# ScalarE's function tables loaded by hand, ahead of use, in a transformer stack on one core

## The chip, the core and the metric

The kernel runs on one core of a Trainium2 chip. A core has five engines that run side by side and meet only through semaphores: TensorE (PE in the profile; its weight loads are a row of their own, PEld), VectorE (DVE), ScalarE (ACT), GpSimd (POOL) and SyncE (SP, which here only starts transfers). The metric is the device time of one execution in microseconds.

## The reference, cut to what matters

Two blocks run one after the other on a sequence of 512 positions with 1024 channels, in fp32. Every norm is `x * rsqrt(mean(x*x) + 1e-6) * gain`.

- The first block projects the normed input to three mixers (gated linear attention, which needs exp, log and silu; sliding-window attention, exp; pooling), weighs their outputs with three sigmoid gates, multiplies by `w_out`, and adds a normed result to `x`. Then a feed-forward with a causal convolution of width 3 over positions: `up = h @ w_up`, each channel convolved over three positions, `gelu(gate) * val @ w_down` (the tanh form of gelu).
- The second block has attention with a forget gate (exp, log), a feed-forward with `silu(gate) * val`, latent attention (exp), a second feed-forward with silu, and a last norm.

Each of the three feed-forwards has 2816 hidden channels: 22 tiles of 128 for the gate half and 22 for the value half.

## The kernel before, in words

Activations lie transposed, channels on the 128 partitions and the 512 positions along the free axis, so an activation of 1024 channels is 8 tiles of 128x512. All weights come as 200 chunks of up to 128x2048 fp32 in the order of use. A chunk passes four engines: SP loads it into `RAW` (two slots); ScalarE copies it into the rounded format as `WHI` (`hi`, L821 to 827); GpSimd subtracts, `WLO = RAW - WHI` (L385), reading both from SBUF; then TensorE takes three matmuls per weight tile (L395 to 397: high by high, high by low, low by high). `hi` for chunk c+1 waits until TensorE is done with chunk c-1, whose slot it takes; it stands in ScalarE's program before the work on the results of chunk c.

Each engine has a program written out by hand with its waits; the order within an engine is that of the code. `stream` (L839) is ScalarE's loop over a stage's chunks: all turns but the last are a loop on the device (`Fori`), the last is written out behind it, because its last cast has the width of the next stage.

The stages are mix, merge, wout, up0, down0, foxf, foxv, foxp, foxo, up1, down1, ckv, dq, mlap, mlao, up2 and down2. In an up stage a chunk holds one gate tile and one value tile; 22 chunks, 11 turns of two, 10 of them in the loop. For chunk q the work goes like this:

- TensorE makes two groups of 24 matmuls, gate and value, into two PSUM banks. A group waits until VectorE has drained the group before the last.
- VectorE drains each group, `U = ps * RSTD` (L1188, one input in PSUM); adds the two remaining taps of the convolution with four instructions on `CV` (L1191); multiplies gate and value (L1188, `CV<-CV`); and writes `ACTH` (L1448) and `ACTL` (L1449, two inputs in SBUF). Only then comes the drain of chunk q+1.
- ScalarE waits for `ACTL` of chunk q-1, makes the first tap of both halves (L1009), waits for the gate half's convolution and applies the function (L1012, gelu or silu), and goes on to the cast of chunk q+2.

The down stage waits for all 22 `ACTL`. A norm's root (`root`, L860) is Ln (L864) and Exp (L866) on the sum of squares that TensorE has summed over partitions (`stats`, L428).

ScalarE can only apply a function of the table set that is loaded. In the kernel before no load is in the program; the compiler puts them in, and the profile shows them as ACT_TABLE_LOAD with the line of the instruction that they precede.

Of the kernel before, what the change touches and what calls it, by code (L numbers as in the profile page):

```python
# [96 lines left out]
def on_chip_model(nc, xT, weights, params, consts, masks16, masks8, gate_up, pool_w, rope, resets, outT):  # L97
    with ExitStack() as ctx:
# [208 lines left out]
        def par(name, at=0, n=1):  # L307
            return PAR[:, bass.ds(PARAM[name] + at, n)]

        def con(name, n=1, at=0):  # L310
            return CON[:, CONST[name] + at:CONST[name] + at + n]
# [3 lines left out]
        def tile(t, j):  # L315

            return t[:, bass.ds(j, 1), :].rearrange("p a n -> p (a n)")
# [502 lines left out]
        def _(act):  # L820
            def hi(c, slot, visit, cols, freed=None):  # L821

                act.wait_ge(w_in[slot], (visit + 1) * 16)
                if freed is not None:

                    act.wait_ge(lin_done, freed)
                act.activation(WHI[:, slot, 0:cols], RAW[:, slot, 0:cols], ACT.Copy).then_inc(w_hi, 1)  # L827

            def apart():


                act.sem_inc(waited, 1)

            def next_of(stage):

                at = ORDER.index(stage) + 1
                return STAGES[ORDER[at]][4] if at < len(ORDER) else None

            def stream(stage, turns, groups, body, last_freed=None):  # L839


                first, g0, _, n, cols = STAGES[stage]
                per, total = len(groups), None
                assert turns * per == n

                def one(i, k, width):
                    if width is not None:
                        c = first + k + 1
                        hi(i * per + c, c % 2, i * (per // 2) + c // 2 if per % 2 == 0 else (i * per + c) // 2, width,
                           i * (GROUPS[stage] // turns) + (g0 + groups[k]))  # L850
                    body(i, k)

                if turns > 1:
                    with act.Fori(0, turns - 1) as i:
                        for k in range(per):
                            one(i, k, cols)
                for k in range(per):
                    one(turns - 1, k, cols if k < per - 1 else next_of(stage))

            def root(site, n, target):  # L860

                at = STAT_AT[site]
                act.wait_ge(stat_done, at + 1)
                act.activation(target[:, :], ps[:, 7, :], ACT.Ln, bias=con("eps"), scale=1.0 / n).then_inc(ln_done, 1)  # L864
                act.wait_ge(ln_done, at + 1)
                act.activation(target[:, :], target[:, :], ACT.Exp, scale=-0.5).then_inc(rstd_done, 1)  # L866

            def square(j, slot, source, site):

                act.wait_ge(sumsq, j + (SQ_AT[site] + 1))  # L870
                apart()
                act.activation(SQ[:, slot, :], source, ACT.Square).then_inc(sq_done, 1)  # L872

            def h_tile(j, slot, gain, site, squares=True):

                apart()
                act.activation(tile(HH, j), tile(X, j), ACT.Copy, scale=par(gain, j)).then_inc(h_hi, 1)
                if squares:
                    square(j, slot, tile(X, j), site)

            def each_tile(body, n=KD):
                with act.Fori(0, n // 2) as i:
                    for k in range(2):
                        body(i * 2 + k, k)

            act.wait_ge(par_in, 16 * 7)
            act.wait_ge(x_in, 16)
            for j in range(KD):
# [6 lines left out]
            def cast(c):  # L895

                done = 2 * (c - 1) - (c - 2 >= 7)
                hi(c, c % 2, c // 2, SLOT if c < 12 else next_of("mix"), done)
# [37 lines left out]

            act.wait_ge(drained, 2 + 23)
            act.activation(FT[:, F_R:F_R + 4, :], FT[:, F_R:F_R + 4, :], ACT.Silu).then_inc(g_silu, 1)
            cast(12)
            def head_square(h):  # L940
                act.wait_ge(g_o, h + 1)
                if h >= 2:

                    act.wait_ge(g_ss, h - 1)
                act.activation(SQ[:, h % 2, :], ps[:, 2 + h, :], ACT.Square).then_inc(g_sq, 1)
# [33 lines left out]
            def gate(i, k):  # L979
                act.wait_ge(drained, i * 12 + (e0 + 2 * k + 3))  # L980
                act.activation(G[:, k % 2, :], Z[:, k % 2, :], ACT.Sigmoid).then_inc(gated, 1)

            stream("merge", KD // 2, (0, 2, 4, 6, 8, 10), gate)
            e0 = STAGES["wout"][2]

            def fb_squares(i, k):
# [4 lines left out]

            stream("wout", 2, (0, 2), fb_squares)
            root("mixpost", D, RSTD)
            each_tile(lambda j, k: (act.wait_ge(x_done, j + 1), h_tile(j, k, "ffnpre0", "ffnpre0")))
            root("ffnpre0", D, RSTD)

            def ffn(f, down_body):
                e0 = STAGES[f"up{f}"][2]
                func = ACT.Gelu_apprx_tanh if f == 0 else ACT.Silu

                def taps(i, k):
                    q = i * 2 + k

                    act.wait_ge(acts, q + (KF * f + 1))
                    for m in range(2):
                        at = q * 8 + 4 * m
                        act.wait_ge(drained, q * 2 + (e0 + m + 3))
                        apart()
                        act.activation(CV[:, m, :], U[:, m, 2:2 + T], ACT.Identity, bias=par(f"conv{f}", at + 3),  # L1009
                                       scale=par(f"conv{f}", at + 2)).then_inc(tap, 1)  # L1010
                    act.wait_ge(conv_done, q + (KF * f + 1))
                    act.activation(CV[:, 0, :], CV[:, 0, :], func).then_inc(act_done, 1)  # L1012

                stream(f"up{f}", KF // 2, (0, 2), taps)
                stream(f"down{f}", 4, (0, 1, 2, 3), down_body)

            def x_tiles(stage, gain, site):
# [16 lines left out]
            def fb_squares_2(i, k):  # L1034
                if k % 2:
                    j = i * 2 + k // 2
                    act.wait_ge(drained, i * 2 + (e0 + k // 2 + 3))
                    square(j, k // 2, tile(FB, j), "ffnpost")

            ffn(0, fb_squares_2)  # L1040
            root("ffnpost", D, RSTD)
            each_tile(lambda j, k: (act.wait_ge(x_done, j + (KD + 1)), h_tile(j, k, "fox", "fox")))
            root("fox", D, RSTD)

# [32 lines left out]
            def fox_pair(turn_, r, width, last=False):  # L1077
                p = turn_ * 2 + r
                if width is not None:

                    c = first + r + 2
                    hi(p + (first + 2), c % 2, turn_ + c // 2, width, p * 2 + (g0 + 2))
                if not last:
                    stage_values(p + 1, 1 - r)
                for h in range(2):
                    softmax_exp(p * 2 + h, h, 2 + 3 * h, FP[:, h, :])
                for h in range(2):
                    copy_turned(p * 2 + h, 2 + 3 * h, FPT[:, h, :])
                act.wait_ge(a_o, p * 2 + 2)
                apart()  # L1090
                act.activation(tile(FOH, p), ps[:, 2, :], ACT.Copy).then_inc(a_hi, 1)
# [8 lines left out]
                fox_pair(i, 1, SLOT)  # L1100
            fox_pair(FOX_H // 4 - 1, 0, next_of("foxp"))
            fox_pair(FOX_H // 4 - 1, 1, None, True)
            e0 = STAGES["foxo"][2]

            def out_tiles(i, k):
# [6 lines left out]
            root("ffnpre1", D, RSTD)  # L1112
            ffn(1, x_tiles("down1", "kvin", "kvin"))
            root("kvin", D, RSTD)

            def latent_tiles(source, target, gain, e, n):
                for j in range(n):
# [6 lines left out]
            latent_tiles(CKV, LH, "kvn", STAGES["ckv"][2], LORA_K)  # L1124
            hi(c + 2, (c + 2) % 2, (c + 2) // 2, SLOT, g0 + 2)
            root("kvn", LORA_K * P, RSTDK)
            for j in range(KD):

                if j == 0:
                    act.wait_ge(lin_done, g0 + 3)  # L1130
                act.activation(HH[:, j, :], X[:, j, :], ACT.Copy, scale=par("mla", j)).then_inc(h_hi, 1)
# [11 lines left out]
            def mla_head(p, odd, width):  # L1143
                n = p * 2 + odd
                if width is not None:

                    c = first + 2 + odd
                    hi(n + (first + 2), c % 2, p + c // 2, width, p * 8 + (g0 + (8 if odd else 5)))
                softmax_exp(n + FOX_H, odd, 2 + 3 * odd, MP[:, :])
                copy_turned(n + FOX_H, 2 + 3 * odd, MPT[:, :])  # L1150
                act.wait_ge(a_o, n + (FOX_H + 1))
                apart()
                act.activation(tile(MOH, n), ps[:, 2 + 3 * odd, :], ACT.Copy).then_inc(a_hi, 1)
# [5 lines left out]
                mla_head(p, 1, SLOT)  # L1159
            mla_head(MLA_H // 2 - 1, 0, next_of("mlap"))  # L1160
            mla_head(MLA_H // 2 - 1, 1, None)
            e0 = STAGES["mlao"][2]

            def out_tiles_2(i, k):
# [662 lines left out]
```

## Time and profile before

| | |
|---|---|
| device time, 3 runs | 2683.84, 2687.25 (median), 2687.91 us |
| profiled execution: span | 2686.7 us |
| TensorE busy | 2392.4 us, 89% of the span |
| VectorE busy | 1050.9 us, 39% |
| ScalarE busy | 921.8 us, 34% |
| GpSimd busy | 837.1 us, 31% |
| mean granted TensorE clock | 0.936 |
| chain of waits that ended last, by engine | PE 86%, DVE 6%, issue 4%, ACT 3%, POOL 1% |

The profile is of one execution; the span runs from its first to its last instruction, and the profile gives no time of that execution beside it. It is 0.55 us below the median of the runs. Busy time is the union of an engine's instructions. Matmuls overlap in the pipe, so that one of 0.39 us may follow the one before by 0.23 us. "issue" in a wait stands for time in which the profile shows no releaser.

### The profile page before, as it was taken

Reading aid. Unit: us, or ns where it says so; the run is one execution under the profiler, and the core shown is the slowest. Engines: PE = TensorE matmul, PEld = TensorE weight load, DVE = VectorE, ACT = ScalarE, POOL = GpSimd, SP = SyncE. Lnnn points to the kernel's source line nnn. Section 1 sums busy time; section 2 is a strip of 40 time slices with the busy share of each in tenths; the row PEclk is TensorE's granted clock in tenths of the full one; section 3 lists DMA queues with packets and bytes.
Section 4 is the critical chain, followed back from the end, with each engine's and each line's share of the span. In section 5 each row is a group of like instructions: output and inputs, shape, how many; then the busy total and the mean of one; then the engine's idle time right before and its main releaser. Section 6 shows DMA issues by size and latency. Waiting matters only on the chain.

```text
span 2686.7 us, 30214 instructions
## 1 busy us (share of the span) xinstructions
PE 2392.4 (89%) x10784; PEld 1868.6 (70%) x10784; DVE 1050.9 (39%) x1590; ACT 921.8 (34%) x1194; POOL 837.1 (31%) x204
## 2 busy tenths in 40 slices
PE   4997459986999897799899998989999999999897
PEld 3885338874788685766578886866766767788685
DVE  3551233344455502445435554123333321455501
ACT  3223222223544322344444442243232222544321
POOL 2320004432344342322134443342222223344342
PEclk9996569998999998899999999988999999999998
DMA  3110002231222222111022221222111112222221
GB/s 142 65 58 23 0 12 94 94 109 47 78 94 94 74 86 82 64 62 47 32 79 94 94 94 65 96 97 79 47 47 56 53 47 94 78 94 94 74 87 73
DMA packets 30175, 194.68 MB, mean 72 GB/s; under 512 B 3361, under 2 KB 3505, under 8 KB 13617
## 3 DMA queue, kind: packets, MB, share of 16 engines
q1 hardware_dynamic: 30128, 194.06, 20.3%
q8 instruction: 30, 0.49, 0.1%
q14 instruction: 17, 0.13, 0.0%
HBM read 191.95 MB, written 2.10 MB: 72 GB/s over the span
## 4 chain that ended last, share of the span: by engine, by line
PE 86%; DVE 6%; issue 4%; ACT 3%; POOL 1%; DVEq 0%; ACTq 0%; POOLq 0%
PE ps L395 23%; PE ps L396 22%; PE ps L397 22%; PE ps L657 5%; PE ps L680 3%; PE ps L420 1%; PE ps L422 1%; PE ps L421 1%; PE ps L671 1%; PE ps L489 1%; PE ps L428 1%; POOL WLO L385 1%; ACT SP L963 1%; PE ps L548 1%; PE ps L659 1%
## 5 line engine op out<-in xcount | busy, mean ns | idle before, releaser
L385 POOL TENSOR_TENSOR WLO<-RAW,WHI 128x2048 fp32r<-128x2048 f32 (+2 forms) x200 | 836.9, 4185 | 1820.3 <-ACT WHI L827 1820.3
L395 PE MATMUL ps<-HH,WHI 128*128 128x512 f32 x1600 | 640.0, 400 | 14.3 <-DVE HL L1191 9.5
L396 PE MATMUL ps<-HL,WHI 128*128 128x512 f32 x1600 | 629.4, 393 | 0.0
L397 PE MATMUL ps<-HH,WLO 128*128 128x512 f32 x1600 | 628.7, 393 | 0.0
L827 ACT ACTIVATE WHI<-RAW 128x2048 fp32r<-128x2048 f32 (+2 forms) x200 | 344.9, 1725 | 269.5 <-PE ps L397 206.2
L395 PEld LDWEIGHTS ps<-HH,WHI 128*128 128x128 f32 x1600 | 304.6, 190 | 98.1 <-issue 27.1
L396 PEld LDWEIGHTS ps<-HL,WHI 128*128 128x128 f32 x1600 | 304.8, 190 | 65.0 <-issue 2.6
L397 PEld LDWEIGHTS ps<-HH,WLO 128*128 128x128 f32 x1600 | 304.0, 190 | 65.0
L395 PE MATMUL ps<-ACTH,WHI 128*128 128x512 f32 x528 | 212.3, 402 | 27.3 <-DVE ACTL L1449 27.3
L1009 ACT ACTIVATE CV<-U,PAR 128x512 f32<-128x512 f32 x132 | 107.8, 817 | 367.1 <-DVE U L1188 367.1
L396 PE MATMUL ps<-ACTL,WHI 128*128 128x512 f32 x528 | 211.5, 400 | 0.0
L397 PE MATMUL ps<-ACTH,WLO 128*128 128x512 f32 x528 | 211.3, 400 | 0.0
L1188 DVE TENSOR_TENSOR U<-ps,RSTD 128x512 f32<-128x512 f32 x132 | 90.8, 688 | 299.4 <-PE ps L397 299.2
L1191 DVE SCALAR_TENSOR_TENSOR CV<-U,PAR,CV 128x512 f32<-128x512 f32 x264 | 192.0, 748 | 20.1 <-ACT CV L1009 1.0
L1476 DVE TENSOR_TENSOR X<-X,ps 128x512 f32 x32 | 22.0, 687 | 305.7 <-PE ps L397 305.7
L395 PEld LDWEIGHTS ps<-ACTH,WHI 128*128 128x128 f32 x528 | 101.1, 191 | 52.8 <-issue 28.5
L396 PEld LDWEIGHTS ps<-ACTL,WHI 128*128 128x128 f32 x528 | 101.1, 191 | 24.4
L397 PEld LDWEIGHTS ps<-ACTH,WLO 128*128 128x128 f32 x528 | 100.9, 191 | 24.6
L428 PE MATMUL ps<-SUMSQ,CON 128*128 128x512 f32 x22 | 20.1, 1010 | 108.8 <-DVE SUMSQ L1204 108.8
L1508 DVE TENSOR_REDUCE NM<-ps 128x1 f32<-128x512 f32 (+3 forms) x128 | 58.4, 488 | 73.4 <-PE ps L659 73.4
L428 PEld LDWEIGHTS ps<-SUMSQ,CON 128*128 128x128 f32 x22 | 4.9, 271 | 114.7 <-DVE SUMSQ L1204 73.0
L872 ACT ACTIVATE SQ<-X 128x512 f32 (+1 forms) x56 | 34.8, 621 | 144.2 <-DVE X L1476 138.6
(252 smaller groups left out, 3287.4 us busy)
## 6 DMA issues: line engine op xcount, KB each, us to landing
RAW<-weights SPq DMA_DIRECT2D x127, 1024.0 KB, 4.8
RAW<-weights SPq DMA_DIRECT2D x48, 704.0 KB, 4.0
RAW<-weights SPq DMA_DIRECT2D x24, 768.0 KB, 4.1
X<-xT SPq DMA_DIRECT2D x1, 2048.0 KB, 10.1
outT<-X SPq DMA_DIRECT2D x1, 2048.0 KB, 6.3
RESET<-resets SPq DMA_DIRECT2D x1, 512.0 KB, 10.6
RAW<-weights SPq DMA_DIRECT2D x1, 512.0 KB, 3.6
CS<-rope SPq DMA_DIRECT2D x1, 512.0 KB, 4.2
```

The source lines that it names most:

```text
L385: pool.tensor_tensor(WLO[:, slot, 0:cols], RAW[:, slot, 0:cols], WHI[:, slot, 0:cols].bitcast(F32), ALU.subtract).then_inc(w_lo, 1)
L395: pe.matmul(out, wh, hh, start=first, stop=False)
L396: pe.matmul(out, wh, hl, start=False, stop=False)
L397: return pe.matmul(out, wl, hh, start=False, stop=last)
L428: pe.matmul(ps[:, 7, :], ones, SUMSQ[:, :], start=True, stop=True).then_inc(stat_done, 1)
L657: pe.matmul(ps[:, B + bank, col:col + length], q_[:, i * P:(i + 1) * P], k_[:, 0:length], start=m == 0, stop=False)
L680: mm = pe.matmul(out[:, j * P:T], values(j), turned[:, bank * T + col:bank * T + col + length], start=j == 0, stop=j == NT - 1)
L827: act.activation(WHI[:, slot, 0:cols], RAW[:, slot, 0:cols], ACT.Copy).then_inc(w_hi, 1)
L1009: act.activation(CV[:, m, :], U[:, m, 2:2 + T], ACT.Identity, bias=par(f"conv{f}", at + 3), scale=par(f"conv{f}", at + 2)).then_inc(tap, 1)
L1188: return dve.tensor_tensor(out, a, b, ALU.mult)
L1191: return dve.scalar_tensor_tensor(out, a, scalar, b, op0, op1)
L1508: last = dve.tensor_reduce(NM[:, r, i:i + 1], ps[:, B + bank, col:col + length], AX.X, ALU.max, negate=True)
```

## The change

A helper `table(name)` loads a named table set at the place where it stands in ScalarE's program. It is called with `natural_log` at the start of the program, behind the Silu of the mix stage, behind the merge stage, behind the roots mixpost, ffnpost, kvin and kvn, behind each up stage, and behind the stages foxp and mlap; with `sigmoid_and_others` ahead of the merge stage; and with gelu's or silu's set ahead of each up stage. These are 16 loads in one execution. Nothing else differs.

```
+            def table(name):
+                act.preload_act_table_set(name)
+
+            table("natural_log")
             act.wait_ge(par_in, 16 * 7)
             act.wait_ge(x_in, 16)
...
             act.activation(FT[:, F_R:F_R + 4, :], FT[:, F_R:F_R + 4, :], ACT.Silu).then_inc(g_silu, 1)
+            table("natural_log")
             cast(12)
...
+            table("sigmoid_and_others")
             stream("merge", KD // 2, (0, 2, 4, 6, 8, 10), gate)
+            table("natural_log")
...
             stream("wout", 2, (0, 2), fb_squares)
             root("mixpost", D, RSTD)
+            table("natural_log")
...
             def ffn(f, down_body):
...
+                table("gelu_apprx_tanh_and_others" if f == 0 else "silu_and_others")
                 stream(f"up{f}", KF // 2, (0, 2), taps)
+                table("natural_log")
                 stream(f"down{f}", 4, (0, 1, 2, 3), down_body)
...
             root("ffnpost", D, RSTD)
+            table("natural_log")
...
             fox_pair(FOX_H // 4 - 1, 1, None, True)
+            table("natural_log")
             e0 = STAGES["foxo"][2]
...
             root("kvin", D, RSTD)
+            table("natural_log")
...
             root("kvn", LORA_K * P, RSTDK)
+            table("natural_log")
             for j in range(KD):
...
             mla_head(MLA_H // 2 - 1, 1, None)
+            table("natural_log")
             e0 = STAGES["mlao"][2]
```

## Rows read from the trace of the kernel before

**Rows 1.** The groups by line and form, ScalarE: table loads, and what waits behind them.

```profile
L827 ACT ACT_TABLE_LOAD x36 | 46.2, 1283 | 0.7
...
L1012 ACT ACT_TABLE_LOAD x30 | 38.5, 1283 | 0.5
...
L864 ACT ACTIVATE RSTD<-ps,CON 128x512 f32<-128x512 f32 x10 | 6.9, 687 | 15.5 <-PE ps L428 15.5
```

**Rows 2.** Waits of TensorE's weight loads, 690 to 920 us: sum, times, longest.

```profile
PEld ps L395 <- issue: 4.9, 10, 0.5
PEld ps L395 <- DVE U L1188: 0.4, 1, 0.4
```

**Rows 3.** The timeline of ScalarE in one iteration of up0: start us, us, what, idle before.

```profile
791.03 1.28 ACT L827 ACT_TABLE_LOAD   x1
...
800.75 1.28 ACT L1012 ACT_TABLE_LOAD   x1
```

**Rows 4.** The timeline of GpSimd, up0.

```profile
705.58 4.61 POOL L385 TENSOR_TENSOR WLO<-RAW,WHI 128x2048 fp32r<-128x2048 f32 x1 [6.61 <-ACT WHI L827]
...
804.56 4.89 POOL L385 TENSOR_TENSOR WLO<-RAW,WHI 128x2048 fp32r<-128x2048 f32 x1 [5.63 <-ACT WHI L827]
...
903.83 4.86 POOL L385 TENSOR_TENSOR WLO<-RAW,WHI 128x2048 fp32r<-128x2048 f32 x1 [5.63 <-ACT WHI L827]
...
925.36 3.37 POOL L385 TENSOR_TENSOR WLO<-RAW,WHI 128x1408 fp32r<-128x1408 f32 x1 [7.33 <-ACT WHI L827]
```

**Rows 5.** The timeline of VectorE in up0: inside the loop, then the last two chunks.

```profile
804.30 0.69 DVE L1449 TENSOR_TENSOR ACTL<-CV,ACTH 128x512 f32 x1
...
899.63 3.20 DVE L1191 SCALAR_TENSOR_TENSOR CV<-U,PAR,CV 128x512 f32<-128x512 f32 x4
...
903.79 0.43 DVE L1448 TENSOR_SCALAR ACTH<-CV 128x512 f32 x1
904.34 4.89 DVE L1449 TENSOR_TENSOR ACTL<-CV,ACTH 128x512 f32 x1
909.16 1.44 DVE L1188 TENSOR_TENSOR U<-ps,RSTD 128x512 f32<-128x512 f32 x2
910.92 3.21 DVE L1191 SCALAR_TENSOR_TENSOR CV<-U,PAR,CV 128x512 f32<-128x512 f32 x4 [0.33 <-ACT CV L1009]
...
925.87 3.14 DVE L1448 TENSOR_SCALAR ACTH<-CV 128x512 f32 x1
929.13 0.69 DVE L1449 TENSOR_TENSOR ACTL<-CV,ACTH 128x512 f32 x1
```

**Rows 6.** The timeline of ScalarE over the last two chunks of up0, and after down0.

```profile
901.85 1.90 ACT L827 ACTIVATE WHI<-RAW 128x2048 fp32r<-128x2048 f32 x1
...
923.92 1.36 ACT L827 ACTIVATE WHI<-RAW 128x1408 fp32r<-128x1408 f32 x1
...
1066.10 0.72 ACT L877 ACTIVATE HH<-X,PAR  x1 [2.88 <-DVE X L1462]
```

**Rows 7.** The timeline of TensorE at two chunk starts and at the start of down0.

```profile
710.31 0.49 PE L395 MATMUL ps<-HH,WHI 128*128 128x512 f32 x1
...
909.89 0.50 PE L395 MATMUL ps<-HH,WHI 128*128 128x512 f32 x1
...
930.16 0.79 PE L395 MATMUL ps<-ACTH,WHI 128*128 128x512 f32 x1 [9.10 <-DVE ACTL L1449]
```

**Rows 8.** The chain of waits that ended last, in order of time: start us, us, what.

```profile
2536.66 3.15 DVE ACTH L1448
```

**Rows 9.** The groups by line of ScalarE, seven iterations of the mlap loop.

```profile
L827 ACT ACTIVATE WHI<-RAW 128x2048 fp32r<-128x2048 f32 x15 | 28.5, 1902 | 9.7 <-PE ps L422 9.7
```

**Rows 10.** The timeline of ScalarE at the start of the program.

```profile
15.88 1.28 ACT L877 ACT_TABLE_LOAD   x1 [15.88 <-DMA RESET<-resets]
```

**Rows 11.** The timelines of ScalarE and VectorE behind the root kvn.

```profile
1801.86 4.99 ACT L1131 ACTIVATE HH<-X,PAR 128x512 fp32r<-128x512 f32 x8
...
1803.74 5.39 DVE L1191 SCALAR_TENSOR_TENSOR HL<-X,PAR,HH 128x512 fp32r<-128x512 f32 x8
```

More of the change, by code:

```diff
@@ L884, in each_tile, with table @@
                         body(i * 2 + k, k)
+            def table(name):
+                act.preload_act_table_set(name)
+            table("natural_log")
             act.wait_ge(par_in, 16 * 7)
@@ L938, in _ @@
             act.activation(FT[:, F_R:F_R + 4, :], FT[:, F_R:F_R + 4, :], ACT.Silu).then_inc(g_silu, 1)
+            table("natural_log")
             cast(12)
@@ L981, in gate @@
                 act.activation(G[:, k % 2, :], Z[:, k % 2, :], ACT.Sigmoid).then_inc(gated, 1)
+            table("sigmoid_and_others")
             stream("merge", KD // 2, (0, 2, 4, 6, 8, 10), gate)
+            table("natural_log")
             e0 = STAGES["wout"][2]
@@ L993, in _ @@
             root("mixpost", D, RSTD)
+            table("natural_log")
             each_tile(lambda j, k: (act.wait_ge(x_done, j + 1), h_tile(j, k, "ffnpre0", "ffnpre0")))
@@ L1012, in taps @@
                     act.activation(CV[:, 0, :], CV[:, 0, :], func).then_inc(act_done, 1)
+                table("gelu_apprx_tanh_and_others" if f == 0 else "silu_and_others")
                 stream(f"up{f}", KF // 2, (0, 2), taps)
+                table("natural_log")
                 stream(f"down{f}", 4, (0, 1, 2, 3), down_body)
@@ L1041, in _ @@
             root("ffnpost", D, RSTD)
+            table("natural_log")
             each_tile(lambda j, k: (act.wait_ge(x_done, j + (KD + 1)), h_tile(j, k, "fox", "fox")))
@@ L1102, in _ @@
             fox_pair(FOX_H // 4 - 1, 1, None, True)
+            table("natural_log")
             e0 = STAGES["foxo"][2]
@@ L1114, in _ @@
             root("kvin", D, RSTD)
+            table("natural_log")
             def latent_tiles(source, target, gain, e, n):
@@ L1126, in _ @@
             root("kvn", LORA_K * P, RSTDK)
+            table("natural_log")
             for j in range(KD):
@@ L1161, in _ @@
             mla_head(MLA_H // 2 - 1, 1, None)
+            table("natural_log")
             e0 = STAGES["mlao"][2]
```

## The prediction

> **What bounds the kernel now.** I read the shares of busy time first, and TensorE is busy for 89% of the span, so a change on ScalarE counts only where TensorE waits for it. The second view is the groups of ScalarE by line and form [rows 1]. The compiler's loads stand there with 1283 ns each. 66 of them are at two lines, 36 at the cast (L827) and 30 at the feed-forward's function (L1012). The timeline shows where: in each of the 10 loop turns of an up stage one load precedes the first cast of the turn and one the first function [rows 3]; the last turn, outside the loop, has none. Third, the waits of TensorE's weight loads over up0 [rows 2]: 10 times, 0.5 us each, 4.9 us in all. The profile names no releaser, but the rows do: GpSimd's subtraction that begins at 705.58 ends at 710.19 [rows 4], and the first matmul of the next chunk starts at 710.31 [rows 7]. So a load delays a cast, the cast the subtraction, and that TensorE, once per turn. Fourth, the chain of waits [rows 8]: ahead of a down stage it passes through an ACTH of 3.15 us, an instruction that takes 0.43 elsewhere [rows 5].
>
> **What a load costs beside its own time.** That last row is the key. GpSimd's subtraction and VectorE's instructions on SBUF shut each other out. In the loop ACTL starts at 804.30, just ahead of the subtraction at 804.56, and takes 0.69; the subtraction takes 4.89 in place of 4.61 [rows 4, 5]. In the turn without loads ACTH starts at 903.79 and the subtraction at 903.83; the subtraction gets in when ACTH is done, and ACTL, ready at 904.34, takes 4.89 [rows 4, 5]. The two drains queue behind it on VectorE: the first begins at 909.16, and the next chunk's first matmul waits for it and starts at 909.89 [rows 5, 7]. This is the one wait that the profile puts down to VectorE's U [rows 2]. The load is thus also a delay by which VectorE passes ahead of GpSimd.
>
> **The change part by part.** I count in the profiled execution (2686.7 us) and add the 0.55 us by which the median lies above it.
>
> *The loads inside the up loops go.* With gelu's or silu's set loaded ahead, the state on entry is that at the end of a turn. Where that holds now, no turn has a load: the seven mlap turns enter with Exp's set and have none among their groups; their casts are in rows 9. So 60 loads leave the three up loops, and six of the same kind the merge loop, where TensorE does not wait for them (taken at 0; at most six times 1.28).
>
> Now every chunk is like the one at 899.63. From the first convolution instruction to the first drain of the next chunk it is 909.16 - 899.63 = 9.53 us; from that drain to the next convolution, through the drain, the tap and its wait, 910.92 - 909.16 = 1.76 [rows 5]. The ring VectorE, ScalarE, GpSimd, VectorE therefore takes 11.29 us a chunk. It repeats itself: the function follows the second convolution instruction and the cast the function, so each subtraction again begins just behind ACTH. TensorE's part is shorter and waits. At present, from the chunk that starts at 710.31 to that at 909.89, 18 chunks take 199.58 us, 11.09 each [rows 7]. The loop thus loses its TensorE stall of 0.5 us every second chunk and gets a smaller one at every chunk: 0.20 us more per chunk, times 20, +4.0 us per feed-forward, +12.1 in all. The bounds are the case without collision (-4.9 each) and the one in which ACTH itself is shut out (+10.2 each, below).
>
> *The load behind an up stage.* Now the last subtraction starts at 925.36, half a microsecond ahead of ACTH at 925.87, which takes 3.14 [rows 4, 5]; ACTL follows at 929.13, and TensorE, idle for 9.1 us, starts at 930.16 [rows 7]. With the load of 1.28 (and about 0.1 that the cast now gains by overlapping the function), the cast at 923.92 [rows 6] and the subtraction come 1.37 later, at 926.73. ACTH then runs from 925.87 in 0.43, ACTL from 926.42 (0.55 later, as 903.79 to 904.34), 0.3 ahead of GpSimd. Gain 3.14 - 0.43 = 2.7 us, three times: -8.1. The delayed subtraction serves the second chunk of down; the first takes TensorE 33 matmuls, over 7 us, which covers it. Bounds: 0, if GpSimd still comes first, and -2.7.
>
> *The first load* moves from 15.88, where it stands between the landing of the inputs and the first work [rows 10], to the idle time before. All behind it shifts, up to a wait for the first weights: between 0 and -1.28. I take -1.2.
>
> *Ln's loads ahead of the roots.* After its load each of ten roots still waits for TensorE, 15.5 us together [rows 1], so these loads are hidden and their going gives nothing. The ones put behind mixpost and ffnpost fall into a wait: behind ffnpost's, HH waits 2.88 us for VectorE's X [rows 6], more than 1.28. The one behind kvn does not: eight HH (4.99 us from 1801.86) feed eight HL (from 1803.74), for which TensorE waits [rows 11]. HH comes 1.4 later; the first HH is done 0.7 after its start, at 1803.97, and HL can start at about 1804.1. Cost 0.35, bounds 0 and 1.28.
>
> *The other loads by hand* (behind the Silu, merge, kvin, foxp and mlap) delay a cast by up to 1.28. The cast feeds a chunk that TensorE wants only after the one before, ten microseconds of matmuls; I take 0, bounds 0 and 1.28 each. The loads ahead of merge and the up stages stand where the compiler's stand now: 0. What GpSimd's later starts do to VectorE there I take as nothing, because VectorE waits for TensorE at those places.
>
> Sum: +12.1 - 8.1 - 1.2 + 0.35 = +3.1 us, 2689.8 in the profile's time, **2690 us** as a median. About 0.2% (5.4 us) is what a measurement of this kernel can tell from no change, so the forecast is no change.
>
> **The rivals.**
>
> *No collision: the loops gain.* If ACTL gets in ahead of GpSimd at every chunk, as it does at 804.30 [rows 5], TensorE's stalls go: 3 x -4.9 - 8.1 - 1.2 + 0.35 = -23.7, 2663.6 us. For it: all loop turns now run so. Against it: they do with the loads, and the one turn without them does not.
>
> *The change does not take the loads out of the loops.* If the compiler treats a loop's body by itself, the loops stay as they are: -8.1 - 1.2 + 0.35 = -9, 2678 us. Against it are the mlap turns [rows 9]. The Trainium skill (ScalarE activation tables: per-element evaluation and per-set limits, section Table sets in the compiler and the runtime) says that loads are placed per block by the longest run, which would speak for this rival. The trace does not bear the rule out: it would give one load per up turn, and there are two.
>
> *GpSimd first: slower.* Between ACTH and the subtraction there are only 0.04 us. If without loads the subtraction starts ahead of ACTH, ACTH is shut out too, as at 925.87 [rows 5]. The subtraction then ends at about 4.15 + 4.61 = 8.8 us after the convolution's start, ACTH 0.28 later (929.01 after 928.73), ACTL takes another 0.12 + 0.69, and the drain begins at 9.85 in place of 9.53. The ring is 11.6 us; 60 x 0.51 = +30.7, in all +22, 2709 us. It decides from 0.04 us of earlier start. The Trainium skill (SBUF, State Buffer, section on its two separate sides) states that whichever of the two starts first holds the shared port pair for its whole instruction, and the rows at 925.36 and 925.87 agree.
>
> **How the numbers follow.** Forecast 0.58, no collision 0.14, loads stay 0.12, GpSimd first 0.12, something else 0.04. The forecast's own range is 2684 to 2697: 0.1 us in the ring is 6 us in 60 chunks, and the gain behind the up stages may be smaller. The range of 0.8 takes in the loads that stay and most of no collision: 2661 to 2700. Faster: 0.14 + 0.12 and 0.07 of the forecast's share, 0.33. Slower: 0.12, 0.16 of that share and 0.01, 0.29. Same: 0.38.
>
> **What would show it.** Some 40 loads are left, none inside the up and merge loops. In an up loop ACTL takes 4.9 us at each chunk, the subtractions start 11.29 us apart, and TensorE's waits are put down to U and come at every chunk. Ahead of each down stage ACTH takes 0.43 and the chain loses its 3.15. The first cast comes a microsecond earlier. I am wrong if ACTL stays at 0.69 inside the loops, if loads remain there, or if ACTH is the one that waits.

## The result, and the profile after

The changed kernel takes 2697.7 us (median of 5 runs, 2695.57 to 2699.73) against 2687.08 us for the kernel before on the same chip (5 runs, 2678.3 to 2687.91). The ratio is 1.0047, 95% interval 1.0035 to 1.006: slower by 10.6 us, twice what a measurement can tell from no change. The profiled execution spans 2695.7 us against 2686.7.

Where the 9.0 us are can be read from the timeline of TensorE. From the last matmul group of a norm's statistics (L428) ahead of an up stage to the first matmul on `ACTH` the three up stages took 256.5, 255.4 and 260.8 us before and take 262.7, 260.6 and 266.4 now: +17.0. The rest of the program is 8.0 us shorter, 2.2 of it ahead of the first statistics and 2.2 between these and the statistics mixpost; no other stretch differs by more than 1.1. Little of this is shown to come from the change: the first load accounts for 1.28 of it, and the same stretches are 14.0 us shorter in e1 below, whose edit does not touch them.

ScalarE's groups by form, table loads alone: L888 is the helper.

```profile
L888 ACT ACT_TABLE_LOAD x16 | 20.5, 1283 | 1.0 <-PEq L1835 0.7
L866 ACT ACT_TABLE_LOAD x11 | 14.1, 1283 | 0.2
L962 ACT ACT_TABLE_LOAD x4 | 5.1, 1283 | 0.1
L960 ACT ACT_TABLE_LOAD x3 | 3.8, 1283 | 7.6 <-DVE YL L1382 7.6
L827 ACT ACT_TABLE_LOAD x3 | 3.8, 1283 | 0.1
```

With four lines of one load each there are 41, where there were 104. Of the 36 ahead of casts [rows 1] three are left, in the loop of foxp, and of the 30 ahead of the function none. Less work on ScalarE, and yet a slower kernel. The waits of TensorE's weight loads over up0, 690 to 920 us, say who took the place of the loads:

```profile
PEld ps L395 <- DVE U L1204: 15.5, 20, 1.0
```

Before, ten waits without a releaser and one on U, 5.3 us in all [rows 2]; now twenty, all on VectorE's drain (its line is now L1204). The timeline of VectorE in the loop of up0 (start, duration, what) shows why the drain is late:

```profile
758.26 0.43 DVE L1464 TENSOR_SCALAR ACTH<-CV 128x512 f32 x1
758.81 4.89 DVE L1465 TENSOR_TENSOR ACTL<-CV,ACTH 128x512 f32 x1
763.62 1.28 DVE L1204 TENSOR_TENSOR U<-ps,RSTD 128x512 f32<-128x512 f32 x2
765.66 3.21 DVE L1207 SCALAR_TENSOR_TENSOR CV<-U,PAR,CV 128x512 f32<-128x512 f32 x4 [0.76 <-ACT CV L1018]
...
769.83 0.43 DVE L1464 TENSOR_SCALAR ACTH<-CV 128x512 f32 x1
770.38 4.88 DVE L1465 TENSOR_TENSOR ACTL<-CV,ACTH 128x512 f32 x1
```

`ACTL`, 0.69 us inside the loop before [rows 5], takes 4.9 at every chunk (in 60 of the 66 over the three up stages; before in 3). The timeline of GpSimd in the same stretch holds the partner:

```profile
758.29 4.86 POOL L385 TENSOR_TENSOR WLO<-RAW,WHI 128x2048 fp32r<-128x2048 f32 x1 [6.65 <-ACT WHI L827]
769.86 4.85 POOL L385 TENSOR_TENSOR WLO<-RAW,WHI 128x2048 fp32r<-128x2048 f32 x1 [6.72 <-ACT WHI L827]
781.37 4.86 POOL L385 TENSOR_TENSOR WLO<-RAW,WHI 128x2048 fp32r<-128x2048 f32 x1 [6.65 <-ACT WHI L827]
```

Each subtraction starts 0.03 us behind `ACTH`, gets in when that is done, and `ACTL`, ready 0.52 us later, waits it out. The subtractions are 11.57 and 11.51 us apart; the chunk took 11.09 before [rows 7]. ScalarE's timeline has the part of this ring that was longer than forecast:

```profile
764.68 1.52 ACT L1018 ACTIVATE CV<-U,PAR 128x512 f32<-128x512 f32 x2 [6.47 <-DVE U L1204]
767.34 0.63 ACT L1021 ACTIVATE CV<-CV 128x512 f32<-128x512 f32 x1 [1.14 <-DVE CV L1207]
767.88 1.90 ACT L827 ACTIVATE WHI<-RAW 128x2048 fp32r<-128x2048 f32 x1
```

The first drain of the pair ends at 764.30 (its timeline row one by one: 0.68 from 763.62), and the tap starts 0.38 later. From drain to convolution are 765.66 - 763.62 = 2.04 us, not 1.76.

Behind the up stage the change gives what it was to give. VectorE's last two instructions of up0, and TensorE's first of down0:

```profile
930.36 0.43 DVE L1464 TENSOR_SCALAR ACTH<-CV 128x512 f32 x1
930.91 0.69 DVE L1465 TENSOR_TENSOR ACTL<-CV,ACTH 128x512 f32 x1
```

```profile
931.93 0.79 PE L395 MATMUL ps<-ACTH,WHI 128*128 128x512 f32 x1 [6.38 <-DVE ACTL L1465]
```

`ACTH` is down from 3.14 to 0.43 us and TensorE's gap from 9.10 to 6.38 [rows 5, 7]. At the start of the program ScalarE's load stands in the idle time:

```profile
0.74 1.28 ACT L888 ACT_TABLE_LOAD   x1 [0.74 <-PEq L1835]
14.86 0.72 ACT L877 ACTIVATE HH<-X,PAR 128x512 fp32r<-128x512 f32 x1 [12.83 <-DMA RESET<-resets]
```

### The profile page after: what moved, and what is told of

It reads as the page before. It is cut to its first block, busy times and chain, and to the rows that moved or that the text cites. A ratio compares the mean times of both kernels' runs of the same rounds, so it can differ in the third digit from the quotient of the medians.

```text
span 2695.7 us, 30151 instructions
## 1 busy us (share of the span) xinstructions
PE 2392.8 (89%) x10784; PEld 1860.3 (69%) x10784; DVE 1282.1 (48%) x1590; ACT 832.4 (31%) x1131; POOL 842.6 (31%) x204
## 4 chain that ended last, share of the span: by engine, by line
PE 61%; issue 16%; DVE 15%; ACT 4%; DVEq 2%; POOL 1%; ACTq 0%; POOLq 0%
PE ps L395 15%; PE ps L396 14%; PE ps L397 14%; DVE CV L1207 5%; PE ps L657 5%; PE ps L680 3%; ACT CV L1018 2%; DVE U L1204 2%; DVE CV L1204 2%; PE ps L420 1%; PE ps L422 1%; PE ps L421 1%; PE ps L671 1%; DVE ACTH L1464 1%; PE ps L489 1%
## 5 line engine op out<-in xcount | busy, mean ns | idle before, releaser
L1465 DVE TENSOR_TENSOR ACTL<-CV,ACTH 128x512 f32 x66 | 297.4, 4506 | 8.1
L1018 ACT ACTIVATE CV<-U,PAR 128x512 f32<-128x512 f32 x132 | 101.3, 810 | 427.6 <-DVE U L1204 427.6
L428 PE MATMUL ps<-SUMSQ,CON 128*128 128x512 f32 x22 | 17.0, 863 | 106.6 <-DVE SUMSQ L1220 106.6
L1204 DVE TENSOR_TENSOR U<-ps,RSTD 128x512 f32<-128x512 f32 x132 | 85.1, 678 | 44.8 <-PE ps L397 44.6
L428 PEld LDWEIGHTS ps<-SUMSQ,CON 128*128 128x128 f32 x22 | 4.2, 236 | 112.5 <-DVE SUMSQ L1220 73.0
```

The source lines that it names most:

```text
L1204: return dve.tensor_tensor(out, a, b, ALU.mult)
L1465: dve.tensor_tensor(tile(ACTL, q), CV[:, 1, :], tile(ACTH, q).bitcast(F32), ALU.subtract).then_inc(acts, 1)
```

## The experiments

Theory: a load in the loop was a delay of the cast, and so of GpSimd's subtraction, that let `ACTL` go first. Without it the subtraction gets in between `ACTH` and `ACTL`, and the ring through VectorE, ScalarE and GpSimd becomes longer than TensorE's work on a chunk. The table gives the time, the ratio to the kernel before in the same comparison, and the sum of the three up stages measured as above, in the profiled execution.

| kernel | median us (runs) | ratio, 95% | up stages, us |
|---|---|---|---|
| before | 2687.08 (5) | | 772.7 |
| after | 2697.7 (5) | 1.0047, 1.0035 to 1.006 | 789.7 |
| e1 only up | 2699.88 (4) | 1.006, 1.0037 to 1.0084 | 797.8 |
| e2 all but up | 2674.16 (8) | 0.9966, 0.9954 to 0.9977 | 765.1 |
| e3 load each chunk | 2663.45 (4) | 0.993, 0.9904 to 0.9957 | 754.4 |
| e4 GpSimd waits | 2668.38 (4) | 0.9939, 0.9917 to 0.9961 | 763.5 |
| e5 unrolled | 2686.38 (10) | 1.0001, 0.9989 to 1.0012 | 777.5 |
| e6 no Ln behind up | 2704.97 (4) | 1.0072, 1.005 to 1.0094 | 796.9 |
| e7 only first | 2683.46 (10) | 0.9997, 0.9987 to 1.0008 | 772.5 |
| e8 load, unrolled | 2662.83 (4) | 0.9913, 0.9891 to 0.9936 | 754.6 |
| e9 short delay | 2690.61 (10) | 1.0018, 1.0008 to 1.0029 | 788.5 |
| e10 delay | 2657.32 (4) | 0.9897, 0.9877 to 0.9917 | 754.6 |
| e11 long delay | 2661.15 (4) | 0.9914, 0.9895 to 0.9933 | 753.3 |
| e12 order | 2677.62 (9) | 0.9957, 0.994 to 0.9975 | 767.5 |

**One part alone, and all but that part.** e1 is the kernel before with the helper and one call; e2 is the changed kernel without that call.

```
# e1, against before
+                table("gelu_apprx_tanh_and_others" if f == 0 else "silu_and_others")
                 stream(f"up{f}", KF // 2, (0, 2), taps)
# e2, against after
-                table("gelu_apprx_tanh_and_others" if f == 0 else "silu_and_others")
                 stream(f"up{f}", KF // 2, (0, 2), taps)
```

> The kernel before with one thing of the change: the function's table is loaded ahead of each up loop. Theory (the loads in the loop were a delay that let VectorE's ACTL pass ahead of GpSimd's subtraction): ACTL takes 4.9 us at every chunk, a chunk takes 11.5 us as in the changed kernel, and without the other loads nothing is won back: 2687 + 25 = 2712 us, slower than the changed kernel. Rival (the loss comes from the loads by hand elsewhere in the program): 2687 or less, down to 2672 if TensorE's stalls of 4.9 us per loop go.

> The changed kernel without the loads ahead of the three up loops, so that the 60 loads inside come back. Theory: the loops are as before, ACTH ahead of each down stage takes 0.43 us in place of 3.1, the first load is out of the way: 2687 - 8 - 1 to - 4, 2675 to 2678 us. Rival (the loads by hand elsewhere cost): above 2687 us, near the changed kernel's 2698.

e1 is slower than before by 15.6 us in the median of its comparison (before 2684.26 there), not by the 25 that the theory wanted; but in its up stages, where its edit is, it has them: 797.8 - 772.7 = +25.1. `ACTL` takes 4.9 us in 60 of its 66 chunks, and in up0 the subtractions are 11.50 us apart. In its profiled execution the other 14 were won in stretches that its edit does not touch, 5.5 in the stretch from the first statistics to mixpost and 5.4 in the latent attention; the last section shows one such difference. e2 has the loads in the loops again, and is faster than before: its up stages are shorter by 7.6. So the two parts add up: +25.1 - 7.6 = +17.5, where the change shows +17.0. The load ahead of the loops is the harm, the one behind them the gain.

**The loads back into the loops, without need.** e3 loads the table that is already there, in every chunk, 1.28 us each of pure waste.

```
+                    table("gelu_apprx_tanh_and_others" if f == 0 else "silu_and_others")
                     act.wait_ge(conv_done, q + (KF * f + 1))
                     act.activation(CV[:, 0, :], CV[:, 0, :], func).then_inc(act_done, 1)
```

> The changed kernel with one needless load of the table already in place, just ahead of the function in each of the 66 chunks: 85 us more work on ScalarE. Theory: the load delays the function by 0.8 us and the subtraction with it, so ACTL gets in first and takes 0.69 us; TensorE does not wait in the loops: 10.9 us a chunk, 2698 - 25 - 13 = 2660 us. Rival (the ring is as long as ScalarE's part of it): each chunk 0.6 to 1.3 us longer than the changed kernel's 11.5, 2737 to 2780 us.

2663.45 us: 66 more loads make the changed kernel faster by 34. Its timelines in up0, ScalarE, VectorE and GpSimd:

```profile
773.98 1.28 ACT L888 ACT_TABLE_LOAD   x1
775.27 0.63 ACT L1022 ACTIVATE CV<-CV 128x512 f32<-128x512 f32 x1
775.81 1.91 ACT L827 ACTIVATE WHI<-RAW 128x2048 fp32r<-128x2048 f32 x1
```

```profile
776.96 0.43 DVE L1465 TENSOR_SCALAR ACTH<-CV 128x512 f32 x1
777.51 0.69 DVE L1466 TENSOR_TENSOR ACTL<-CV,ACTH 128x512 f32 x1
```

```profile
777.79 4.88 POOL L385 TENSOR_TENSOR WLO<-RAW,WHI 128x2048 fp32r<-128x2048 f32 x1 [6.02 <-ACT WHI L827]
```

The cast comes later against VectorE's work, the subtraction starts 0.28 behind `ACTL` in place of 0.52 ahead of it, and `ACTL` is back at 0.69. The load delays the function as well, and that costs nothing, because VectorE is at the value half's convolution until 776.00. TensorE's waits in up0 are down to 2.3 us.

**The order asked for, on GpSimd.** e4 has no load in the loop; GpSimd's subtraction waits for the `ACTL` that it got ahead of.

```
+                    if stage[:2] == "up":
+                        pool.wait_ge(acts, c + (KF * int(stage[2]) + 1 - STAGES[stage][0]))
                     pool.wait_ge(w_hi, c + 1)
...
-            dve.sem_inc(acts, 1)
+            dve.sem_inc(acts, 2)
```

The other waits on `acts` are raised by one with it.

> The changed kernel, but in the up stages GpSimd's subtraction for chunk q+2 waits until ACTL of chunk q is written. Theory: as with the needless load, ACTL takes 0.69 us, the subtraction ends 0.4 us before TensorE wants it, 10.9 us a chunk and no load at all in the loop: 2660 us. Rival (not the collision but ScalarE's waits make the ring long): the loop stays at 11.5 us a chunk or grows by the later subtraction, 2698 us or more.

2668.38: the rival's 2698 is out, but the theory's 2660 is not reached. `ACTL` takes 0.69, as the theory wants, and GpSimd starts 0.16 us behind its end (769.59 behind 769.43). But that is later than in e3, and TensorE now waits for `WLO` instead; weight loads over up0:

```profile
PEld ps L397 <- issue: 5.1, 12, 0.5
```

**Where my ring was short.** The 1.76 us had come from the turn that is written out behind the loop [rows 5]. There ScalarE's waits hold constants; in the loop they hold a value computed from the loop's register. e5 writes all turns out.

```
-                if turns > 1:
+                if stage[:2] == "up":
+                    for i in range(turns - 1):
+                        for k in range(per):
+                            one(i, k, cols)
+                elif turns > 1:
                     with act.Fori(0, turns - 1) as i:
```

> The changed kernel with ScalarE's share of the up stages written out turn by turn, so that its waits hold constants in place of a loop's register. In the loop, tap0 starts 0.92 to 1.00 us after the end of ACTL, in the turn that is written out 0.71. Theory (the 0.25 us a chunk by which my ring was too short is the price of the loop's waits on ScalarE): tap0 follows ACTL in 0.71 at every chunk, the subtractions start 11.29 us apart in place of 11.54, 60 x 0.25 = 15 us go: about 2683. Rival (the longer step has another cause, and the written-out turn is shorter for what surrounds it): they stay 11.5 us apart and the time stays at 2698.

2686.38 us, and the ring is the forecast one. VectorE, ScalarE and GpSimd in up0:

```profile
763.79 1.34 DVE L1208 TENSOR_TENSOR U<-ps,RSTD 128x512 f32<-128x512 f32 x2
765.56 3.20 DVE L1211 SCALAR_TENSOR_TENSOR CV<-U,PAR,CV 128x512 f32<-128x512 f32 x4 [0.43 <-ACT CV L1022]
```

```profile
764.58 1.52 ACT L1022 ACTIVATE CV<-U,PAR 128x512 f32<-128x512 f32 x2 [6.20 <-DVE U L1208]
```

```profile
758.46 4.86 POOL L385 TENSOR_TENSOR WLO<-RAW,WHI 128x2048 fp32r<-128x2048 f32 x1 [6.44 <-ACT WHI L827]
769.75 4.86 POOL L385 TENSOR_TENSOR WLO<-RAW,WHI 128x2048 fp32r<-128x2048 f32 x1 [6.44 <-ACT WHI L827]
781.05 4.86 POOL L385 TENSOR_TENSOR WLO<-RAW,WHI 128x2048 fp32r<-128x2048 f32 x1 [6.44 <-ACT WHI L827]
```

765.56 - 763.79 = 1.77 us from drain to convolution, and subtractions 11.29 and 11.30 us apart. The first drain ends at 764.47 and the tap starts 0.11 later, not 0.38. The up stages lose 12.2 us (789.7 to 777.5). The 15 were too many because the 0.25 had been read in up0 alone: there the changed kernel's subtractions are 11.50 and 11.57 us apart by turns, in up1 and up2 11.50, against 11.30 in e5, so that 0.20 to 0.24 us a chunk go. Both chunks of a loop turn pay them, so it is not the step from one turn to the next that costs; whether it is the wait on a register or the computing of its value, e5 does not tell apart.

**The load behind the up stage.** e6 leaves this one call out.

```
                 stream(f"up{f}", KF // 2, (0, 2), taps)
-                table("natural_log")
```

> The changed kernel without Ln's table behind the up stages (in both places that the helper serves); Ln's table is then loaded where the compiler puts it. Theory (the load behind an up stage delays the last cast, so that VectorE's ACTH and ACTL pass ahead of GpSimd's last subtraction): ACTH ahead of the down stages takes 3.1 us again and TensorE's gap there is 9.1 in place of 6.4: 3 x 2.7 = 8.1 more, about 2706. Rival (the shorter gap comes from the longer ring in the loop, not from the load): the gap stays at 6.4, about 2698.

2704.97; up stages +7.2 against the changed kernel. VectorE behind up0:

```profile
930.92 3.14 DVE L1463 TENSOR_SCALAR ACTH<-CV 128x512 f32 x1
934.19 0.69 DVE L1464 TENSOR_TENSOR ACTL<-CV,ACTH 128x512 f32 x1
```

`ACTH` is shut out for 3.14 us again and TensorE's gap is 9.09.

**The first load.** e7 is the kernel before with the helper and `table("natural_log")` at the start.

> The kernel before with one load added, Ln's at the start of the program ahead of the wait for the inputs. Theory: the load at 15.88 goes from behind the landing of the inputs to the idle time before it, the first cast comes 1.2 us earlier and the first statistics end 1.2 to 2.3 us earlier; in all 2685 to 2686, within the measurement's uncertainty of the kernel before. Rival (what follows waits for weights anyway): no difference from the kernel before in the first statistics.

ScalarE's first work:

```profile
0.74 1.28 ACT L888 ACT_TABLE_LOAD   x1 [0.74 <-PEq L1824]
13.96 0.72 ACT L877 ACTIVATE HH<-X,PAR 128x512 fp32r<-128x512 f32 x1 [11.93 <-DMA RESET<-resets]
```

The first statistics come at 34.8 us against 37.9 before; 1.28 of that is the load, and the inputs also landed 1.9 us earlier (13.96 against 15.88, [rows 10]), which the load cannot have done. The time is the same within its interval.

**Does the register still count when ScalarE is not in the longest ring?** e8 is e3 with the turns of e5.

> The changed kernel with a needless load ahead of the function in each chunk, as in the run before that had it in the loop (2663), and with ScalarE's share of the up stages written out turn by turn. Theory (with the load the ring through VectorE, ScalarE and GpSimd is no longer the longest, TensorE is): the shorter waits on ScalarE gain nothing or little, 2658 to 2664, subtractions 10.9 us apart. Rival (the ring still sets the pace there): 0.25 us less a chunk, 60 x 0.25 = 15, about 2648.

2662.83 against 2663.45, up stages 754.6 against 754.4: no. The 0.20 to 0.24 us a chunk count only where the ring sets the pace.

**How much delay, and does it have to be a load?** e9, e10 and e11 are the changed kernel with a copy whose output nothing uses, 32 columns, 512 columns, and 512 twice.

```
                     act.activation(CV[:, 0, :], CV[:, 0, :], func).then_inc(act_done, 1)
+                    apart()
+                    act.activation(SQ[:, 0, 0:512], RSTD[:, 0:512], ACT.Copy)
```

> The changed kernel with an idle ScalarE copy of 32 columns (about 0.2 us, its output is used by nothing) between the function and the next cast of each chunk of the up stages. In the changed kernel the subtraction starts 0.03 us after ACTH and 0.52 us ahead of ACTL, and gets in when ACTH is done, 0.43 us after ACTH's start. Theory (what counts is whether GpSimd is waiting when VectorE pauses between ACTH and ACTL): 0.2 us later it still waits at that moment; ACTL stays at 4.7 to 4.9 us and the time at 2698 (2694 to 2704). Rival (the gain goes in proportion to the delay): some 8 us less, 2690.

> The same with a copy of 512 columns, which takes 0.60 to 0.63 us, 0.5 to 0.6 of it not overlapped with its neighbours. The margin to be won is 0.52 us. Theory: at this edge; where the copy delays the subtraction by more than 0.52, ACTL takes 0.69 and the time is 2658 to 2668, and where it does not, the time is that of the changed kernel, 2698; nothing between, unless chunks differ. Rival (the load had another effect than its length): 2698 to 2704, ACTL 4.9.

> The same with two such copies, 1.0 to 1.2 us. Theory: past the edge, ACTL takes 0.69 at every chunk, the subtractions start 10.9 us apart, 2658 to 2668, as with the needless load. Rival (the load had another effect than its length): ACTL stays at 4.9 and the time at 2698 or, by 60 x 1.1 us, as much as 66 more.

The short one moves the subtraction from 0.03 to 0.16 us behind `ACTH`; VectorE and GpSimd in up0 of e9:

```profile
768.29 0.43 DVE L1466 TENSOR_SCALAR ACTH<-CV 128x512 f32 x1
768.84 4.88 DVE L1467 TENSOR_TENSOR ACTL<-CV,ACTH 128x512 f32 x1
```

```profile
768.45 4.73 POOL L385 TENSOR_TENSOR WLO<-RAW,WHI 128x2048 fp32r<-128x2048 f32 x1 [6.76 <-ACT WHI L827]
```

It still waits when `ACTH` ends, at 768.72, `ACTL` still takes 4.88, and the up stages are 788.5 against 789.7. Its time, 2690.61, is 7 us under that of the changed kernel and would fit the rival; but the up stages, where a gain by the delay would stand, have 1.2 of it, and the latent attention, which the copy does not touch, 5.4. The delay of e10 is just enough:

```profile
766.36 0.69 DVE L1467 TENSOR_TENSOR ACTL<-CV,ACTH 128x512 f32 x1
```

```profile
766.36 5.16 POOL L385 TENSOR_TENSOR WLO<-RAW,WHI 128x2048 fp32r<-128x2048 f32 x1 [5.80 <-ACT WHI L827]
```

Both start at the same hundredth of a microsecond, `ACTL` goes first, and the subtraction takes 5.16, 0.55 more than 4.61. Up stages 754.6: a step of 34 us between delays of 0.12 and 0.52 us (the cast starts so long after the copy's start in each: 766.47 - 766.35 and 764.38 - 763.86). e11, whose subtraction starts 0.52 us behind `ACTL`'s start, gains little more there (753.3). So it need not be a load: a copy that holds the cast back by 0.52 us does it. Delays between 0.12 and 0.52 us were not tried, and e10 has no margin left, where e3 has 0.28 us and e11 0.52.

**The order asked for, on ScalarE.** e12 has the cast wait for the chunk's last convolution instruction.

```
                     act.activation(CV[:, 0, :], CV[:, 0, :], func).then_inc(act_done, 1)
+                    act.wait_ge(ffn_dve, q * 5 + (KF * 5 * f + 3))
```

> The changed kernel with the order asked for in place of a delay: in the up stages the next cast waits for the chunk's last convolution instruction on VectorE, which in the changed kernel ends 1.0 us after the cast's start. Theory: the cast starts 1.0 us later, the subtraction 0.5 us after ACTL's start, ACTL takes 0.69 and the time is 2658 to 2668. Rival (the cast and the subtraction are now too late for TensorE, as in the run in which GpSimd waits for ACTL): stalls of half a microsecond at each or each second chunk, 2668 to 2690.

The rival was right, 2677.62: `ACTL` takes 0.69, but the casts come too late. Its nine times spread from 2666.36 to 2680.31 us, so the finding rests on the up stages of the profiled run, 767.5 us against 754.6 in e10.

```profile
766.78 1.92 ACT L827 ACTIVATE WHI<-RAW 128x2048 fp32r<-128x2048 f32 x1 [1.44 <-DVE CV L1208]
...
777.32 1.92 ACT L827 ACTIVATE WHI<-RAW 128x2048 fp32r<-128x2048 f32 x1 [1.09 <-DVE CV L1208]
```

The convolution ends at 766.24 and 777.12, so the cast starts 0.54 and 0.20 us behind it, 1.4 and 1.1 behind the function's end; TensorE waits 11 times for 6.5 us in up0, up to 0.7 each.

The lowest time is that of e10, 2657.3 us, 30 under the kernel before and 40 under the changed one: the tables by hand, and half a microsecond of idle work in the loop. In the up stages e3, e8, e10 and e11 are within 1.3 us of each other.

## Why the prediction was right, and where its size was off

*The loads leave the loops*: right; 41 are left, none in the up and merge loops.

*Every chunk is like the one at 899.63; `ACTL` 4.9 at each chunk, TensorE's waits on U at each chunk*: right: 60 of 66 `ACTL` take 4.9, and TensorE waits on U 20 times in the window of up0.

*The ring is 9.53 + 1.76 = 11.29 us*: this is the term that was mis-sized. The first part held (U at 763.62 is 4.81 behind `ACTL`'s start, as 909.16 is 4.82 behind 904.34 in [rows 5]); the second is 1.97 to 2.04 in the loop (11.50 to 11.57 less 9.53), because I took it from the written-out turn, where ScalarE's waits hold constants. The loops thus lost 25.1 us in e1 in place of 12.1. e5 gives the terms as forecast: up stages +4.8 against before, where +12.1 - 8.1 = +4.0 was the sum. The trace of before shows the longer step, VectorE's drain and ScalarE's tap in the loop:

```profile
804.90 0.68 DVE L1188 TENSOR_TENSOR U<-ps,RSTD 128x512 f32<-128x512 f32 x1
```

```profile
805.90 0.82 ACT L1009 ACTIVATE CV<-U,PAR 128x512 f32<-128x512 f32 x1 [1.42 <-DVE U L1188]
```

The tap starts 1.00 us after the drain's start here, and 0.94 to 1.01 at the loop's other taps, but 909.94 - 909.16 = 0.78 in the written-out turn. The step should have been taken from the loop.

*The load behind an up stage, -8.1*: -7.6 by e2, -7.2 by e6.

*The first load, -1.2*: the first statistics are 2.2 us earlier, 1.0 of it by an earlier landing of the inputs (14.86 against 15.88). *kvn, +0.35*: the stretch behind its statistics took 48.8 against 48.5 us, but 48.7 to 49.9 in the experiments that have this load and 49.9 in e1, which does not, so this is not shown. *The other loads, 0*: no stretch of theirs is longer by more than 0.3.

*The rivals*: no collision was priced at 2663.6, and e3, in which there is none, takes 2663.45. The condition was not met by the change, and that the price fits so closely is luck: it took 22.8 us off the up stages and 0.85 off the rest, while e3 has 18.3 off the up stages (772.7 to 754.4) and 8.8 off the rest. GpSimd ahead of `ACTH` did not come in the loops. So the forecast's mechanism came, and at 2697.7 instead of 2690, just above the forecast's own range of 2684 to 2697; what I called no change is slower by 0.47%. The total is also nearer than its parts: the up stages are at +17.0 where the sum had +4.0, and the rest is at -8.0 where it had -0.85. The two errors partly cancel, and that is luck, since most of the -8.0 is not shown to come from the change.

## What to carry to other kernels

Before taking idle-looking work off an engine, see which two instructions of other engines it keeps in order, and by what margin: here 0.52 us of ScalarE's time decided over 4.2 us of VectorE's, at 60 chunks. Take each term of a ring from the very place in which the ring will run; a written-out turn and a loop turn of the same code differed by 0.20 to 0.24 us a chunk. Where an order matters, compare the price of asking for it by a semaphore with a plain delay: the two semaphores tried here gave back part of the gain, the delay none.

## What the runs showed of the hardware that was not expected

A wait whose value comes from the loop's register let the next ScalarE instruction start 0.38 us behind its releaser's end, one with a constant 0.11 us (after and e5, the same tap; at the other first taps of the changed kernel's loops in up1 and up2 about 0.3 us).

Which of two instructions that shut each other out went first was decided here by whether GpSimd was waiting at the moment at which VectorE paused: it got in between `ACTH` and `ACTL`, 0.12 us apart, when it was there 0.27 us before `ACTH`'s end (e9), and did not when it came at `ACTL`'s start (e10).

The latent attention stage took 432.6 us in the changed kernel and 427.2 in e9, with the same instructions. The windows of both show the clock (columns: stretch, its length, busy time of PE, PEld, DVE, ACT and POOL, granted clock, DMA share, GB/s), first the changed kernel, then e9:

```profile
1868.60:1876.60 8.00, 7.04 (x11) 2.08 (x10) 1.38 (x2) 2.69 (x3) 4.50 (x1) 0.57 0.06 8
1876.60:1884.60 8.00, 8.00 (x24) 5.17 (x24) 2.63 (x8) 1.59 (x6) 0.00 (x0) 0.58 0.32 123
```

```profile
1866.70:1874.70 8.00, 7.04 (x25) 3.31 (x25) 2.56 (x5) 3.92 (x8) 4.50 (x1) 1.00 0.05 8
1874.70:1882.70 8.00, 8.00 (x52) 7.00 (x50) 2.84 (x7) 1.64 (x5) 0.00 (x0) 1.00 0.32 125
```

TensorE idles for the same 0.96 us in both, at the same place. Over the 16 us that hold this gap the granted clock is 0.57 in one, mostly the lower of the two levels (1.2 GHz), and 1.00 in the other, 2.4 GHz, where twice the matmuls get done. What decides it is not settled; e1's stage took 428.0 as well, so a kernel's total can move by 5 us where nothing of it was changed, and a change is better read in its own stage.
